# The S5 scan in two halves of 32 groups, with the outputs of the first half and the adaLN groups beside the second

## The chip, the core and the metric

The kernel runs on one core of one Trainium2 chip. The metric is the device time of one execution in microseconds, the median of several runs. Before the change it is 1851.8 us.

## The reference

One step of a diffusion backbone with two layers, for 128 context tokens and 512 latent tokens of width 1024. Layer 0 mixes tokens with windowed attention, layer 1 with a bidirectional S5 state-space layer; a SwiGLU channel mixer follows each. Shifts, scales and gates (adaLN) come from a conditioning vector through a matrix w_ada of 12288 columns in all. The change touches the S5 layer: 64 groups of 16 channels, one complex state of 64 numbers for each group and direction.

```python
def s5_direction(u, h0_re, h0_im, lam_re, lam_im, log_dt, b_re, b_im, c_re, c_im, reverse):
    a_re, a_im, bb_re, bb_im = s5_discretise(lam_re, lam_im, log_dt, b_re, b_im)
...
    def chunk(carry, u_blk):
        hr, hi = carry
        bu_r = jnp.einsum('ncgm,gpm->cngp', u_blk, bb_re)
        bu_i = jnp.einsum('ncgm,gpm->cngp', u_blk, bb_im)
        bu_r = bu_r.at[0].add(a_re * hr - a_im * hi)
        bu_i = bu_i.at[0].add(a_re * hi + a_im * hr)
        _, _, sr, si = lax.associative_scan(complex_linear_combine, (a_r, a_i, bu_r, bu_i), axis=0)
        y = jnp.einsum('cngp,gmp->ncgm', sr, c_re) - jnp.einsum('cngp,gmp->ncgm', si, c_im)
        return (sr[-1], si[-1]), y
...
def s5_mixer(h, h0_re, h0_im, w_in, ...):
    u = (h @ w_in).astype(jnp.float32).reshape(n, t, N_GROUPS, SSM_GROUP)
...
    y = y_f + y_b + d_skip.astype(jnp.float32).reshape(N_GROUPS, SSM_GROUP) * u
    y = jax.nn.gelu(y.reshape(n, t, SSM_WIDTH)).astype(h.dtype)
    val, gate = jnp.split(y @ w_glu, 2, -1)
    out = (val * jax.nn.sigmoid(gate)) @ w_out
```

## The kernel before

**Data.** The 640 tokens are 80 chunks of 8 (16 of context, 64 latent). Within a chunk everything is matrices: TensorE computes what a chunk adds to the state, and from the state that enters a chunk and the chunk's inputs its outputs. Only the states at the chunk borders are scanned. They lie in ST, [128 partitions, 82 slots, 2 (re, im), 64 groups]; partitions 0 to 63 hold the forward direction, 64 to 127 the backward one, whose chunks are stored in reverse. The groups go through TensorE in eight tiles T of eight groups (NB = 8).

**Steps of the S5 stage,** in order:

- Inputs, pe_ssm (L1686): for T = 0 to 7, 32 matmuls (L1697) of BT and U8 into PS. scan_inputs (L1741) copies them from PSUM into ST, the two forward views by ScalarE (L1747), the two backward ones by VectorE (L1749). There are views of 16 chunks (64x256) and of 64 chunks (64x1024).
- Scan, dve_ssm (L1801) on VectorE: 16 steps for context and latent tokens together, 48 for the rest of the latent ones. Each step is two multiplications (L1827 with AR, L1828 with AI) and two additions (L1830, L1832).
- Beside it, the adaLN groups 16 to 23 (the third part, 0 to 7 in the names of the change): SP loads 4 x 512 KB of w_ada into RAW (load_ada, L426), one slot as soon as ada_done says that the group before has used it; pe_ada (L560) does 16 matmuls (L572), act_rows (L582) copies them to ROWS, GpSimd stores ROWS to memory (L599). After the last one GpSimd loads MT with eight transfers (L607, the tail of pool_ada), from which pe_mods and dve_mods make the shifts and scales.
- Outputs: entering (L1752) copies the states that enter the chunks of a tile from ST to ENT, a ring of four: the two small views by ScalarE (L1759), the two large ones by VectorE (L1761). For a tile, TensorE does 16 matmuls with TOEP (L1717) and 32 with CPL and ENT (L1719); ScalarE copies the result to YC (L1785); TensorE transposes YC (L1732); ScalarE applies GELU into YIN (L1792). The transposes of tile b are issued behind the matmuls of tile b + 1 and use two pairs of banks by turns.
- CPL (1 MB) and TOEP (8 x 64 KB) of a tile are loaded from memory into two buffers, so those of tile T wait for y(T-2) (semaphore y_ps). load_outputs_matrices (L1676) on SP loads all of tiles 0 to 2 and half of TOEP after that; GpSimd loads the other half (POOL_TOEP = 3).
- Tail: the last transposes, FINS, then ScalarE copies YIN to XH (L1799), VectorE subtracts to XL (L1845), and the stage glu begins on TensorE (L491).

**What sets the order.** Each engine runs its own list in order and waits on semaphores. SP issues load_turn("glu", 0), then all adaLN loads, then the output matrices, then the rest of glu. GpSimd does the stores of U, pool_ada(3), then its part of TOEP. On ScalarE all act_rows come first, then ENT of tiles 0 to 3 once scan_done is set, and ENT of tile T + 4 right behind YC of tile T.

Of the kernel before, what the change touches and what calls it, by code (L numbers as in the profile page):

```python
# [143 lines left out]
def hybrid_step(nc, I, O):  # L144
    ctx = ExitStack()
    with ctx:
# [43 lines left out]
        AR, AI = sb("AR", [P, 2, GROUPS]), sb("AI", [P, 2, GROUPS])  # L190
# [81 lines left out]
        ST, st_end = place("ST", [P, TOK // CHUNK + 2, 2, GROUPS], at=common_end + 4 * KT * TOK)  # L272
# [9 lines left out]
        FIN, e = place("FIN", [GROUPS, 2, P], at=e)  # L282
# [308 lines left out]
        def pool_ada(part):  # L591

            g = nc.gpsimd
            layer, first, end, bank, c0 = ADA_PARTS[part]
            for group in range(GROUPS_IN[part - 1], GROUPS_IN[part]):
                g.wait_ge(rows_read, group + 1)
                at = SLOTS * P * group - MODQ * P * layer
                for s in range(2):
                    g.dma_start(M_SCR[layer, s][:, at:at + SLOTS * P], ROWS[s:P:QUAD, :]).then_inc(rows_out, 16)  # L599
# [850 lines left out]
        def dve_powers():  # L1450
# [212 lines left out]
        POOL_TOEP = 3  # L1663
# [12 lines left out]
        def load_outputs_matrices(sp):  # L1676

            sp.wait_ge(inc_ps, NB)
            for T in range(NB):
                if T >= 2:  # L1680
                    sp.wait_ge(y_ps, T - 1)
                sp.dma_start(CPL[:, T % 2].rearrange("p b r g n -> p b (r g n)"),
                             C_SCR[2 * T:2 * T + 2].rearrange("b p n -> p b n")).then_inc(cp_in[T % 2], 16)
                load_toep(sp, T, range(CHUNK if T < POOL_TOEP else 4), cp_in[T % 2])

        def pe_ssm(pe):  # L1686
            pe.wait_ge(psum_free, BASE["win"] + KT)
# [13 lines left out]
            pe.wait_ge(inc_a, 2 * NB)  # L1701
            pe.wait_ge(inc_v, 2 * NB)
            for group in range(GROUPS_IN[2], GROUPS_IN[3]):
                pe_ada(pe, group, 7)

            for T in range(NB + 1):
                if T < NB:
                    pe.wait_ge(cp_in[T % 2], 16 * sp_loads(T))
                    if T >= POOL_TOEP:
                        pe.wait_ge(toep_in[T % 2], 16 * 4 * sum(t >= POOL_TOEP for t in range(T % 2, T + 1, 2)))  # L1710
                    pe.wait_ge(ent_a, 2 * T + 2)
                    pe.wait_ge(ent_v, 2 * T + 2)
                    if T >= 2:
                        pe.wait_ge(y_ready, T - 1)
                    for g in range(8):
                        out = PS[0:NCHUNK, 2 * (T % 2) + g // 4, P * (g % 4):P * (g % 4) + P]
                        nc.tensor.matmul(out, U8[:, 8 * T + g, :], TOEP[:, T % 2, g, :], start=True, stop=False)  # L1717
                        for r in range(2):
                            ins = nc.tensor.matmul(out, ENT[:, T % 4, r, g, :], CPL[:, T % 2, g // 4, r, g % 4, :], start=False, stop=(r == 1))  # L1719
                    ins.then_inc(y_ps, 1)  # L1720
# [400 lines left out]
```

## Time and profile before

| | us |
|---|---|
| median of 3 runs | 1851.8 (1847.51 to 1856.19) |
| the profiled execution | 1850.16 |
| its span, first to last instruction | 1848.4 |
| TensorE busy (matmul) | 1692.4, 92% |
| VectorE busy | 963.3, 52% |
| ScalarE busy | 573.3, 31% |
| GpSimd busy | 252.4, 14% |
| granted TensorE clock, mean | 0.945 |

In the page's 40 slices of 46 us the row of TensorE reads 9 nearly everywhere and 8, 9, 9, 6, 5 in slices 20 to 24, with its clock at 9, 6, 6, 7, 9 there. The clock is told as a share of 2.4 GHz: 1.00 is that level and 0.50 is 1.2 GHz. The share of DMA is the mean over the core's 16 DMA engines and can read above 1 in a short stretch.

### The profile page before, as it was taken

The numbers are of one execution on the slowest core, as the hardware profiler recorded it, in microseconds if no ns is written. First come the engines' busy times: TensorE is split into PE (matmuls) and PEld (weight loads), VectorE is DVE, ScalarE is ACT, GpSimd is POOL, SyncE is SP. The second block draws the span as 40 slices with busy tenths as digits, with TensorE's granted clock in tenths as the row PEclk, the third lists the DMA queues.
The fourth block names the chain that finished last, engine by engine and source line by source line (L and its number), as shares of the span: only waits on it lengthen the run. The fifth ranks groups of instructions, "written<-read, shape, count | busy, mean of one in ns | idle before, by whom it ended". The sixth has DMA issues, their size and how long they took to land. (4 is left out here: it accounts for less than half of the span.)

```text
span 1848.4 us, 29536 instructions
## 1 busy us (share of the span) xinstructions
PE 1692.4 (92%) x11660; PEld 1558.7 (84%) x11660; DVE 963.3 (52%) x1732; ACT 573.3 (31%) x906; POOL 252.4 (14%) x257
## 2 busy tenths in 40 slices
PE   4996897979999999999899658999989999999996
PEld 2993345979999999999899118999989999999996
DVE  1427665787653675365954893232673232332338
ACT  3225554343222222222543113332253212221221
POOL 0000122222531153111022014000000000000000
PEclk8997999989999999999896679999989999999998
DMA  9422563313443344333266477232123322222212
GB/s 309 108 85 71 207 224 76 77 46 103 131 122 94 107 133 121 93 97 107 58 186 202 168 222 198 59 94 87 46 69 92 90 71 67 79 80 69 63 52 57
DMA packets 267743, 204.35 MB, mean 111 GB/s; under 512 B 27000, under 2 KB 232816, under 8 KB 267632
## 3 DMA queue, kind: packets, MB, share of 16 engines
q1 hardware_dynamic: 235776, 160.09, 29.6%
q10 hardware_dynamic: 25040, 29.70, 5.1%
q0 software_dynamic: 6816, 12.99, 3.0%
q8 instruction: 81, 1.33, 0.3%
q14 instruction: 30, 0.25, 0.0%
HBM read 178.10 MB, written 24.64 MB: 110 GB/s over the span
## 5 line engine op out<-in xcount | busy, mean ns | idle before, releaser
L491 PE MATMUL PS<-XH,WH 128*128 128x320 f32 x2112 | 487.8, 312 | 20.5 <-DVE XL L1029 7.8
L491 PE MATMUL PS<-XL,WH 128*128 128x320 f32 x2112 | 485.2, 311 | 0.0
L491 PE MATMUL PS<-XH,WL 128*128 128x320 f32 x2112 | 484.6, 311 | 0.0
L491 PEld LDWEIGHTS PS<-XH,WH 128*128 128x128 f32 x2112 | 356.4, 190 | 22.1 <-issue 10.6
L456 ACT ACTIVATE WH<-RAW 128x1024 fp32r<-128x1024 f32 x188 | 198.4, 1057 | 557.0 <-PE PS L491 555.7
L491 PEld LDWEIGHTS PS<-XL,WH 128*128 128x128 f32 x2112 | 356.9, 190 | 0.0
L491 PEld LDWEIGHTS PS<-XH,WL 128*128 128x128 f32 x2112 | 356.7, 190 | 0.0
L710 DVE TENSOR_TENSOR HT<-PS,GT 128x640 f32<-128x640 f32 x52 | 42.9, 824 | 420.0 <-PE PS L491 417.9
L461 DVE TENSOR_TENSOR WL<-RAW,WH 128x1024 fp32r<-128x1024 f32 x188 | 245.9, 1333 | 3.8 <-ACT WH L456 2.8
L491 PE MATMUL PS<-HH,WH 128*128 128x320 f32 x832 | 191.1, 311 | 0.0
L491 PE MATMUL PS<-HH,WL 128*128 128x320 f32 x832 | 189.9, 309 | 0.0
L491 PE MATMUL PS<-HL,WH 128*128 128x320 f32 x832 | 189.8, 309 | 0.0
L491 PEld LDWEIGHTS PS<-HH,WH 128*128 128x128 f32 x832 | 139.8, 188 | 0.5
L491 PEld LDWEIGHTS PS<-HL,WH 128*128 128x128 f32 x832 | 139.7, 188 | 0.0
L491 PEld LDWEIGHTS PS<-HH,WL 128*128 128x128 f32 x832 | 139.2, 188 | 0.0
L572 PE MATMUL PS<-RAW,SC 128*32 128x512 f32 x336 | 92.7, 714 | 36.0 <-DMA RAW<-in_w_ada 32.6
L803 DVE SCALAR_TENSOR_TENSOR X<-PS,MODS,X 128x64 f32 (+3 forms) x112 | 38.3, 401 | 132.8 <-PE PS L491 132.8
L572 PEld LDWEIGHTS PS<-RAW,SC 128*32 128x32 f32 x336 | 16.4, 120 | 102.1 <-issue 49.9
L687 ACT ACTIVATE GT<-PS 128x640 f32<-128x640 f32 x52 | 36.6, 705 | 205.7 <-PE PS L491 200.9
L828 DVE SCALAR_TENSOR_TENSOR X<-PS,MODS,X 128x64 f32<-128x64 f32 (+3 forms) x112 | 38.2, 401 | 44.2 <-PE PS L491 44.0
L1561 POOL TENSOR_TENSOR BP<-BB,POWX 128x512 f32<-128x512 f32 x16 | 17.0, 1062 | 319.1 <-DMA b_scratch<-BP 263.9
L1322 PE MATMUL PS<-IDENT,S 128*128 128x128 f32 x240 | 38.3, 297 | 18.4 <-DVE S L1237 11.1
(257 smaller groups left out, 1789.5 us busy)
## 6 DMA issues: line engine op xcount, KB each, us to landing
RAW<-in_ffn_w SPq DMA_DIRECT2D x120, 512.0 KB
RAW<-in_w_ada SPq DMA_DIRECT2D x84, 512.0 KB
c_scratch<-G ACTq DMA_DIRECT2D x32, 256.0 KB, 3.4
b_scratch<-BP ACTq DMA_DIRECT2D x16, 512.0 KB, 2.6
RAW<-in_ssm_w_glu SPq DMA_DIRECT2D x16, 512.0 KB
CPL<-c_scratch SPq DMA_DIRECT2D x8, 1024.0 KB, 5.5
ADA<-in_w_ada SPq DMA_DIRECT2D x12, 512.0 KB
RAW<-in_ffn_w SPq DMA_DIRECT2D x16, 384.0 KB
```

The source lines that it names most:

```text
L456: nc.scalar.activation(WH[:, u], RAW[:, u], ACT.Copy).then_inc(hi_ready, 1)
L461: nc.vector.tensor_tensor(WL[:, u], RAW[:, u], WH[:, u].bitcast(F32), ALU.subtract).then_inc(lo_ready, 1)
L491: ins = nc.tensor.matmul(PS[:, 2 * u + h, 0:HALF], w[:, u, k, :], m[:, k, HALF * h:HALF * h + HALF], start=start, stop=stop)
L572: ins = nc.tensor.matmul(PS[QUAD * u:QUAD * u + QUAD, bank, :], SC[:, 2 * u + k, :], ADA_BUF[group if group < GROUPS_IN[0] else 0][:, u, k ...
L687: nc.scalar.activation(by_half(GT[:, c, :]), halves(4 * c), func).then_inc(silu_done, 1)
L710: nc.vector.tensor_tensor(by_half(HT[:, c, :]), halves(4 * c + 2), by_half(GT[:, c, :]), ALU.mult).then_inc(psum_free, 2)
L803: ins = nc.vector.scalar_tensor_tensor(out=dst, in0=src, scalar=col[:, s:s + 1], in1=dst, op0=ALU.mult, op1=ALU.add)
L828: ins = v.scalar_tensor_tensor(out=dst, in0=src, scalar=col[:, s:s + 1], in1=dst, op0=ALU.mult, op1=ALU.add)
L1322: ins = nc.tensor.transpose(PS[:, 4 + j % 2, P * k:P * k + P], S[:, 4 * (t % 2) + j, P * k:P * k + P], IDENT[:, :])
L1561: pchain.link(g.tensor_tensor(out[0], bb[0], pw[0], ALU.mult))
```

## The change

ST gets a dimension for two halves of 32 groups (tiles 0 to 3 and 4 to 7), and AR and AI become one constant ARI. A scan step becomes one multiplication that makes both products and two additions, for one half at a time: half 0 waits for the inputs of tiles 0 to 3, half 1 for all. Since VectorE is scanning by then, ScalarE makes all four copies into ST for tiles 4 to 7 and all four copies into ENT for tiles 0 to 3. The output tiles 0 to 3 and the adaLN groups are put in one order by hand, OUTPUT_ORDER for TensorE and GpSimd, ACT_ORDER for ScalarE and sp_ssm for SP. The transposes use one pair of banks (4 and 5) in place of two, and tile T's wait for the GELU of tile T - 1.

```diff
-        AR, AI = sb("AR", [P, 2, GROUPS]), sb("AI", [P, 2, GROUPS])
+        HG = GROUPS // 2
+        ARI = sb("ARI", [P, 2, 2, 2, HG])
...
-        ST, st_end = place("ST", [P, TOK // CHUNK + 2, 2, GROUPS], at=common_end + 4 * KT * TOK)
+        ST, st_end = place("ST", [P, TOK // CHUNK + 2, 2, 2, HG], at=common_end + 4 * KT * TOK)
...
-        SC1, e = place("SC1", [P, 2, 2, GROUPS], at=e)
-        SC2, e = place("SC2", [P, 2, 2, GROUPS], at=e)
+        SC1, e = place("SC1", [P, 2, 2, 2 * HG], at=_e)
...
-            pool_ada(3)
-            for T in range(POOL_TOEP, NB):
+            for kind, n in OUTPUT_ORDER:
+                if kind == "ada":
+                    pool_rows(3, GROUPS_IN[2] + n)
+                elif n + 2 < 6:
+                    load_toep(g, n + 2, range(4, CHUNK), toep_in[n % 2])
+                if (kind, n) == ("ada", 7):
+                    pool_columns(3)
+            for T in (6, 7):
                 load_toep(g, T, range(4, CHUNK), toep_in[T % 2])
...
-        POOL_TOEP = 3
+        POOL_TOEP = 2
...
+        def load_third(sp, n):
+            layer, col = divmod(ADA_SECOND + SLOTS * n, MODQ)
+            w = I["w_ada"][layer].rearrange("(u k p) n -> u p k n", p=P, u=SLOTS)
+            for u in range(SLOTS):
+                if n:
+                    sp.wait_ge(ada_done, ADA_SECOND + SLOTS * (n - 1) + u + 1)
+                else:
+                    sp.wait_ge(hi_ready, ADA_THIRD_AT - SLOTS + 1 + u)
+                    sp.wait_ge(lo_ready, ADA_THIRD_AT - SLOTS + 1 + u)
+                sp.dma_start(RAW[:, u].rearrange("p k m -> p (k m)").rearrange("p (k n) -> p k n", k=2),
+                             w[u][:, :, P * col:P * col + SLOTS * P]).then_inc(raw_in[u], 64)
+        def load_output_matrices(sp, T):
+            if T >= 2:
+                sp.wait_ge(y_ps, T - 1)
+            else:
+                sp.wait_ge(inc_ps, NB)
+            sp.dma_start(CPL[:, T % 2].rearrange("p b r g n -> p b (r g n)"),
+                         C_SCR[2 * T:2 * T + 2].rearrange("b p n -> p b n")).then_inc(cp_in[T % 2], 16)
+            load_toep(sp, T, range(CHUNK if T < POOL_TOEP else 4), cp_in[T % 2])
+        def sp_ssm(sp):
+            load_third(sp, 0)
+            load_output_matrices(sp, 0)
+            load_third(sp, 1)
+            load_output_matrices(sp, 1)
+            load_third(sp, 2)
+            load_third(sp, 3)
+            for T in range(2, 6):
+                load_output_matrices(sp, T)
+                if T + 2 < 8:
+                    load_third(sp, T + 2)
+            for T in range(6, NB):
+                load_output_matrices(sp, T)
+        OUTPUT_ORDER = [("ada", 0), ("ada", 1), ("ada", 2), ("y", 0), ("ada", 3), ("y", 1), ("ada", 4), ("y", 2), ("ada", 5),
+                        ("y", 3), ("ada", 6), ("ada", 7)] + [("y", T) for T in range(4, 8)]
+        def inputs_by(T):
+            return 2 * (T + 1) + 2 * max(T - 3, 0), 2 * min(T + 1, 4)
+        def pe_outputs(pe, T):
+            pe.wait_ge(cp_in[T % 2], 16 * sp_loads(T))
+            if T >= POOL_TOEP:
+                pe.wait_ge(toep_in[T % 2], 16 * 4 * sum(t >= POOL_TOEP for t in range(T % 2, T + 1, 2)))
+            pe.wait_ge(ent_a, entered_by(T)[0])
+            if T >= 4:
+                pe.wait_ge(ent_v, entered_by(T)[1])
+            if T >= 2:
+                pe.wait_ge(y_ready, T - 1)
+            for g in range(8):
+                out = PS[0:NCHUNK, 2 * (T % 2) + g // 4, P * (g % 4):P * (g % 4) + P]
+                nc.tensor.matmul(out, U8[:, 8 * T + g, :], TOEP[:, T % 2, g, :], start=True, stop=False)
+                for r in range(2):
+                    ins = nc.tensor.matmul(out, ENT[:, T % 4, r, g, :], CPL[:, T % 2, g // 4, r, g % 4, :], start=False, stop=(r == 1))
+            ins.then_inc(y_ps, 1)
+        def pe_output_transposes(pe, b):
+            pe.wait_ge(y_ready, b + 1)
+            if b:
+                pe.wait_ge(gelu_done, b)
+            for t in range(CHUNK):
+                ins = nc.tensor.transpose(PS[:, 4 + t // 4, NCHUNK * (t % 4):NCHUNK * (t % 4) + NCHUNK],
+                                          YC[:, t, :], IDENT[0:NCHUNK, 0:NCHUNK])
+            ins.then_inc(yt_ps, 1)
+        def entered_by(T):
+            return 4 * min(T + 1, 4) + 2 * max(T - 3, 0), 2 * max(T - 3, 0)
 
...
-                    pe.wait_ge(inc_a, 2 * T - 2)
-                    pe.wait_ge(inc_v, 2 * T - 2)
+                    pe.wait_ge(inc_a, inputs_by(T - 2)[0])
+                    pe.wait_ge(inc_v, inputs_by(T - 2)[1])
...
+            pe.wait_ge(inc_a, inputs_by(NB - 1)[0])
+            pe.wait_ge(inc_v, inputs_by(NB - 1)[1])
+            for kind, n in OUTPUT_ORDER:
+                if kind == "ada":
+                    pe_ada(pe, GROUPS_IN[2] + n, 7)
+                else:
+                    pe_outputs(pe, n)
+                    if n:
+                        pe_output_transposes(pe, n - 1)
+            pe_mods(pe, 3)
+            pe_output_transposes(pe, NB - 1)
...
+        ACT_ORDER = [("rows", 0), ("rows", 1), ("ent", 0), ("rows", 2), ("ent", 1), ("yc", 0), ("rows", 3), ("ent", 2), ("yc", 1),
+                     ("gelu", 0), ("rows", 4), ("ent", 3), ("yc", 2), ("gelu", 1), ("rows", 5), ("yc", 3), ("gelu", 2), ("rows", 6),
+                     ("rows", 7)] + [(kind, T + d) for T in range(4, NB) for kind, d in (("ent", 0), ("yc", 0), ("gelu", -1))] + [
+                     ("gelu", NB - 1)]
...
-                scan_inputs(a, T, scan_views()[0:2], inc_a)
+                scan_inputs(a, T, scan_views()[0:2 if T < 4 else 4], inc_a)
...
+            for kind, n in ACT_ORDER:
+                if kind == "rows":
+                    act_rows(GROUPS_IN[2] + n, 7)
+                elif kind == "ent":
+                    if n in (0, 4):
+                        a.wait_ge(scan_done, 1 + n // 4)
+                    entering(a, n, entering_views() if n < 4 else entering_views()[0::2], ent_a)
+                elif kind == "yc":
+                    a.wait_ge(y_ps, n + 1)
...
+                    a.wait_ge(yt_ps, n + 1)
+                    a.activation(by_half(YIN[:, n, :]), halves(4), ACT.Gelu_apprx_tanh).then_inc(gelu_done, 1)
...
+        def scan_views_of(half):
+            both = ST[:, 0:2 * (CCH + 1), half].rearrange("p (a s) r g -> p a s (r g)", s=CCH + 1)
+            one = ST[:, :, half].rearrange("p s r g -> p s (r g)")
+            return both, one
+        def run(half, trips, first, n, count0):
+            v = nc.vector
+            both, one = scan_views_of(half)
+            with loop(v, trips) as i:
+                for u in range(16):
+                    c = count0 + 3 * 16 * i + 3 * u
+                    s = first + 16 * i + u
+                    if n == 2:
+                        last = both[:, :, bass.ds(s - 1, 1), :].rearrange("p a s n -> p (a s) n")
+                        now = both[:, :, bass.ds(s, 1), :].rearrange("p a s n -> p (a s) n")
+                    else:
+                        last, now = one[:, bass.ds(s - 1, 1)], one[:, bass.ds(s, 1)]
+                    t = SC1[:, 0:n]
+                    v.tensor_tensor(t, last.unsqueeze(2).to_broadcast([P, n, 2, 2 * HG]),
+                                    ARI[:, half].rearrange("p t r g -> p t (r g)").unsqueeze(1).to_broadcast([P, n, 2, 2 * HG]),
+                                    ALU.mult).then_inc(scan_t, 1)
+                    v.wait_ge(scan_t, c + 1)
+                    v.tensor_tensor(now, now, t[:, :, 0], ALU.add).then_inc(scan_t, 1)
+                    t = t.rearrange("p n t (r g) -> p n t r g", r=2)
+                    now = now.rearrange("p n (r g) -> p n r g", r=2)
+                    v.wait_ge(scan_t, c + 2)
+                    v.tensor_tensor(now, now, t[:, :, 1, ::-1, :], ALU.add).then_inc(scan_t, 1)
+                    v.wait_ge(scan_t, c + 3)
...
-            for T in range(NB):
+            for half in range(2):
+                v.wait_ge(inc_a, inputs_by(4 * half + 3)[0])
+                v.wait_ge(inc_v, inputs_by(4 * half + 3)[1])
+                c = 3 * LCH * half
+                run(half, CCH // UN, 1, 2, c)
+                run(half, (LCH - CCH) // UN, 2 * CCH + 2, 1, c + 3 * CCH)
+                v.tensor_copy(FINS[:, :, HG * half:HG * half + HG], ST[:, CCH, half]).then_inc(scan_done, 1)
+            for T in range(4, NB):
                 entering(v, T, entering_views()[1::2], ent_v)
```

## Rows read from the trace of the kernel before

**Rows 1.** Timeline of TensorE (start us, us, engine line op, count, idle before with its releaser)

```profile
1021.87 3.64 PE L572 MATMUL PS<-RAW,SC 128*32 128x512 f32 x16 [2.43 <-ACT ST L1747]
...
1029.72 6.80 PE L572 MATMUL PS<-RAW,SC 128*32 128x512 f32 x16 [4.21 <-DMA RAW<-in_w_ada]
...
1104.70 0.69 PE L1717 MATMUL PS<-TOEP,U 128*80 128x128 f32 x2 [6.49 <-DVE ENT L1761]
...
1122.53 0.71 PE L1717 MATMUL PS<-TOEP,U 128*80 128x128 f32 x2 [3.62 <-DMA TOEP<-k_scratch]
...
1130.42 0.72 PE L1732 MATMUL PS<-IDENT,YC 80*128 80x80 f32 x8
...
1138.99 0.42 PE L1717 MATMUL PS<-TOEP,U 128*80 128x128 f32 x2 [2.06 <-DMA TOEP<-k_scratch]
...
1144.27 0.72 PE L1732 MATMUL PS<-IDENT,YC 80*128 80x80 f32 x8
...
1164.66 0.72 PE L1732 MATMUL PS<-IDENT,YC 80*128 80x80 f32 x8
...
1170.18 0.87 PE L491 MATMUL PS<-XH,WH 128*128 128x320 f32 x2 [2.62 <-DVE XL L1845]
```

**Rows 2.** Timeline of VectorE, three places of the scan

```profile
1021.87 0.42 DVE L1827 TENSOR_TENSOR SC<-ST,AR 128x256 f32<-128x256 f32 x1
...
1023.00 0.42 DVE L1832 TENSOR_TENSOR ST<-ST,SC 128x256 f32<-128x256 f32 x1
1023.46 0.43 DVE L1827 TENSOR_TENSOR SC<-ST,AR 128x256 f32<-128x256 f32 x1
...
1070.14 0.29 DVE L1827 TENSOR_TENSOR SC<-ST,AR 128x128 f32<-128x128 f32 x1
...
1070.92 0.29 DVE L1832 TENSOR_TENSOR ST<-ST,SC 128x128 f32 x1
1071.24 0.29 DVE L1827 TENSOR_TENSOR SC<-ST,AR 128x128 f32<-128x128 f32 x1
...
1101.67 0.23 DVE L1839 COPY FINS<-ST 128x128 f32<-128x128 f32 x1 [0.21 <-DVE ST L1832]
```

**Rows 3.** Groups by form, VectorE, 970 to 1175 (busy us, mean ns of one)

```profile
L944 DVE TENSOR_SCALAR MODS<-MODS 128x16 f32<-128x16 f32 x2 | 0.3, 174 | 0.1
```

**Rows 4.** Timelines of VectorE and ScalarE, copies into ST for tiles 3 and 7

```profile
991.41 2.33 DVE L1749 COPY ST<-PS 64x256 f32<-64x256 f32 x2 [6.82 <-PE PS L1697]
...
1019.47 2.30 ACT L1747 ACTIVATE ST<-PS 64x256 f32<-64x256 f32 x2 [4.48 <-PE PS L1697]
```

**Rows 5.** Groups by form of ScalarE and VectorE, 970 to 1175, then ScalarE's timeline

```profile
L1747 ACT ACTIVATE ST<-PS 64x1024 f32<-64x1024 f32 x8 | 15.4, 1928 | 0.0
...
L1761 DVE COPY ENT<-ST 64x1024 f32<-64x1024 f32 x16 | 21.5, 1342 | 15.8 <-PE PS L1719 15.5
...
1137.03 1.02 ACT L1785 ACTIVATE YC<-PS 80x1024 f32<-80x1024 f32 x1 [2.65 <-PE PS L1732]
1138.08 1.33 ACT L1759 ACTIVATE ENT<-ST 64x256 f32<-64x256 f32 x2
1139.43 0.70 ACT L1792 ACTIVATE YIN<-PS 128x640 f32<-128x640 f32 x1
```

**Rows 6.** Stretches: length, busy us of PE, PEld, DVE, ACT, POOL, PEclk, DMA share, GB/s

```profile
1029.70:1091.00 61.30, 40.72 (x96) 7.12 (x96) 56.55 (x200) 3.58 (x6) 6.64 (x12) 0.70 0.59 203
...
1095.00:1105.00 10.00, 3.21 (x14) 0.80 (x15) 9.36 (x28) 3.57 (x6) 1.11 (x2) 0.78 1.11 287
...
1122.50:1127.70 5.20, 5.17 (x24) 5.17 (x25) 0.00 (x0) 0.88 (x2) 0.00 (x0) 0.50 0.98 215
...
1130.60:1144.40 13.80, 11.74 (x114) 11.62 (x113) 5.38 (x4) 6.11 (x8) 7.26 (x8) 1.00 0.89 229
```

**Rows 7.** Timeline of GpSimd, and the summary of line 607 (durations in ns, min/median/max)

```profile
1107.04 9.03 POOL L607 DMA_DIRECT2D MT<-m_scratch  x8 [6.81 <-DMA m_scratch<-ROWS]
...
L607 POOL DMA_DIRECT2D MT<-m_scratch x24: 487/498/1478, 250.8 to 1114.6; - x24
```

More of the change, by code:

```diff
@@ L591, in pool_ada, with pool_rows, pool_columns @@
         def pool_ada(part):
+            for group in range(GROUPS_IN[part - 1], GROUPS_IN[part]):
+                pool_rows(part, group)
+            pool_columns(part)
+        def pool_rows(part, group):
             g = nc.gpsimd
             layer, first, end, bank, c0 = ADA_PARTS[part]
[L595 to L599, printed above, removed]
+            g.wait_ge(rows_read, group + 1)
+            at = SLOTS * P * group - MODQ * P * layer
+            for s in range(2):
+                g.dma_start(M_SCR[layer, s][:, at:at + SLOTS * P], ROWS[s:P:QUAD, :]).then_inc(rows_out, 16)
+        def pool_columns(part):
+            g = nc.gpsimd
+            layer, first, end, bank, c0 = ADA_PARTS[part]
             g.wait_ge(rows_out, 32 * (GROUPS_IN[part] - GROUPS_IN[0]))
@@ L1699, in pe_ssm @@
                 ins.then_inc(inc_ps, 1)
[L1701 to L1720, printed above, removed]
-                if T:
-                    b = T - 1
-                    if T == NB:
-                        pe.wait_ge(gelu_done, NB - 2)
-                        pe_mods(pe, 3)
-                        pe.wait_ge(mods_read, 4)
-                    pe.wait_ge(y_ready, b + 1)
-                    pe.wait_ge(rows_read, GROUPS_IN[3])
-                    if b >= 2:
-                        pe.wait_ge(gelu_done, b - 1)
-                    for t in range(CHUNK):
-                        ins = nc.tensor.transpose(PS[:, 4 + 2 * (b % 2) + t // 4, NCHUNK * (t % 4):NCHUNK * (t % 4) + NCHUNK],
-                                                  YC[:, t, :], IDENT[0:NCHUNK, 0:NCHUNK])
-                    ins.then_inc(yt_ps, 1)
@@ L1801, in dve_ssm @@
         def dve_ssm():
             v = nc.vector
-            v_link(v.memset(ST[:, 0, :, :], 0.0))
-            v_link(v.tensor_copy(ST[:, CCH + 1, :, :], H0[:, :, :]))
-            for T in range(NB):
+            v_link(v.memset(ST[:, 0], 0.0))
+            v_link(v.tensor_copy(ST[:, CCH + 1], H0[:, :, :].rearrange("p r (h g) -> p h r g", h=2)))
+            for T in range(4):
                 scan_inputs(v, T, scan_views()[2:4], inc_v)
-            v.wait_ge(inc_a, 2 * NB)
-            v.wait_ge(inc_v, 2 * NB)
@@ L1836, in dve_ssm @@
-            UN = 16
-            c = run(CCH // UN, 1, 2, 0)
-            run((LCH - CCH) // UN, 2 * CCH + 2, 1, c)
-            v.tensor_copy(FINS[:, :, :], ST[:, CCH, :, :]).then_inc(scan_done, 1)
-            for T in range(NB):
+            UN = 16
+            for half in range(2):
[5 more added lines that the diff above has]
+                v.tensor_copy(FINS[:, :, HG * half:HG * half + HG], ST[:, CCH, half]).then_inc(scan_done, 1)
@@ L1929, in _ @@
                     load_turn(sp, name, 0)
[L1930 to L1931 removed]
+                    sp_ssm(sp)
                     for i in range(1, COUNT[name] // SLOTS):
```

65 lines of the change are left out of this document (11 added, 54 removed).

## The prediction

> **What bounds the kernel now.** I read the page's slices first: TensorE is busy for nine tenths nearly everywhere, and its clock and busy share fall together in one place, between 970 and 1170 us. That is the S5 layer, the only stretch that the change touches, so its length is what counts. The rest of the kernel after it (glu, wout, the second feed-forward) starts when the stage glu starts, at 1170.2 [rows 1].
>
> Inside it there are three parts, which the timelines show. Up to 1021.9 the eight input tiles go from TensorE to ST. Then VectorE scans alone for 79.8 us, from 1021.87 to 1101.67 [rows 2]. Beside that scan TensorE runs the eight adaLN groups of the third part, each waiting for its weights (the idle time stands in brackets) [rows 1]. Then come the eight output tiles and the tail to 1170.2: y0 starts at 1104.70, released by the copies into ENT, the last output transposes but one stand at 1164.66, and glu starts 5.5 us later. So the present path is scan (80), outputs (60), tail (5.5), and the groups are hidden under the scan: the wait of y0 names ENT, not the weights.
>
> **The scan.** Before, a step has two multiplications that don't wait for each other and two additions. With both streams (256 columns) a step takes 1023.46 − 1021.87 = 1.59 us, with one (128 columns) 1071.24 − 1070.14 = 1.10 us [rows 2]. 16 × 1.59 + 48 × 1.10 = 78.2; the remaining 1.6 us are the turns of the loops. After, one multiplication has as many columns as one of the old ones (half the groups, both products at once), and the two additions have half of them; each waits for the one before. The spacing of two dependent operations is 0.46 us at 256 columns and 0.32 us at 128 [rows 2]. Of 64 columns there is no row. The bounds are 0.32 (no cheaper than 128) and about 0.20 (the 16-column operation of 0.174 us [rows 3] plus the 0.03 by which spacing exceeds the 0.29 us of a 128-column operation). The same slope from 256 to 128 columns gives 0.26, which I take. A step is 0.46 + 2 × 0.32 = 1.10 with both streams and 0.32 + 2 × 0.26 = 0.84 with one; half a scan is 16 × 1.10 + 48 × 0.84 + 1.6 = 59.5 us, two halves are 119. The change thus makes the scan itself 39 us longer, and buys two things with that.
>
> First, half 0 starts when tiles 0 to 3 are in ST, at 991.41 + 2.33 = 993.7 [rows 4], 28 us ahead of the old start. It ends near 1053.6, and half 1, following on the same engine, near 1113.5 with the copy of FINS. That is 12 us later than the old end. Second, only four output tiles are left behind that end. The old eight took 60 us, 7.5 each, so at first sight some 30 − 12 = 18 us are won. The next three parts eat most of it.
>
> **Input tiles on ScalarE.** For tiles 4 to 7 ScalarE now makes all four copies: two of them took 2.33 us [rows 4], four take about 4.7 to 5. TensorE gives a tile every (1019.47 − 991.41) / 4 = 7.0 us there, so only the last one shows: the first adaLN group starts near 1024.5 and not at 1021.87. Nothing on the path depends on that, since half 1 starts at 1053.9.
>
> **First half of the outputs, beside the second scan.** ENT of tiles 0 to 3 now falls to ScalarE alone: two copies of 256 columns, 1.33 together, and two of 1024, of which ScalarE has no row from ST. The bounds for one are 1.34 (VectorE's) and 1.93 (ScalarE's own copy of 1024 from PSUM) [rows 5]; I take 1.9, the same engine. A tile is 5.1 us, so y0 starts near 1053.8 + 5.1 = 1059. The engine has idled before, and a y tile after such an idle took 1122.53 to 1130.42, 7.9 us, against 1138.99 to 1144.27, 5.3 us; the granted clock was 0.50 (the level of 1.2 GHz) for the first 5.2 us of the slow one [rows 1, 6]. So y0 ends near 1066.9 and the fourth group (index 3) near 1070.5 (3.64 us as the first group took).
>
> From there an adaLN group and an output tile alternate until group 7. For one such pair TensorE needs 3.6 + 5.3 + 0.7 (transposes) = 9.6 us at the high clock, and 2.6 more if one stretch at the low clock falls into each pair: 12.2. The DMA engines need, per group of weights, 61.3 × 0.59 / 6 = 6.0 us of a full engine set, and per tile of output matrices 13.8 × 0.89 / 2 = 6.1 [rows 6], 12.1 together, or 11 at the share of 1.11 that they reach when both kinds queue. Before, the two kinds of loads lay one behind the other in time; now SP queues them alternately: tile T's matrices wait for y(T−2) and stand ahead of a group's weights in SP's queue, and those weights are issued only when the group before has been computed. Nothing hides this: both resources want about 12 us a pair, which I take. GpSimd has the same order, rows out before its part of the matrices, and lies inside it. Four pairs after 1070.5 group 7 ends near 1118.5 (1114.5 if a pair takes 11). Before, the groups were done ahead of the scan's end; now the last one ends behind it, and y4 stands behind that group on TensorE and ENT of tile 4 behind its ROWS copy on ScalarE: 3.58 / 6 = 0.6 [rows 6] and 1.33 [rows 5], 2.1 us with the handing over (0.1 a wait). y4 starts near 1120.6.
>
> **Second half of the outputs.** Here the new order on ScalarE costs. Before, ENT of tile T+4 was made right after YC of tile T, tiles ahead. Now it reads ent T, yc T, gelu T−1, ent T+1: y(T+1) waits for a chain that only starts when the transposes behind y(T) are done. From rows: YC, ENT and YIN (in another order) take 1137.03 to 1140.13, 3.1 us [rows 5]. TensorE idles 3.1 us ahead of y5, y6 and y7. Is the clock then low? After a wait of 2.06 it was not, after 2.62 (start of glu, 0.87 us for a pair of matmuls at first) and 3.62 it was [rows 1, 6]. 3.1 lies between rows that both show the low clock, so I take 7.9 us for each of these. From y4 to the start of glu: 5.3 + 3 × (0.7 + 3.1 + 7.9) + 6.3 = 46.7 us, where 6.3 is the old tail of 5.5 and 0.8 for the last transposes, which now share one pair of banks and wait for the GELU of tile 6. The matrices of tile 6 are asked for at y4's end and took 1138.99 − 1130.42 = 8.6 us before [rows 1]; y6 starts 15.5 us after it, so they are hidden, as are those of tile 7 (issued at y5's end).
>
> GpSimd issues its part of tile 6 only behind the eight loads of MT (pool_columns). These took 9.03 us before, behind a wait of 6.81 for the rows, while the same loads took 0.498 each in the median of all 24 [rows 7]. From 1118.5 the sum is 0.6 for ROWS, 2 × 0.55 for its stores (6.64 / 12 [rows 6]), 6.8, 9.0 and 8.6 for the matrices: 1144.6, against y6's start near 1141.4: up to 3 us late if the loads are again slow, in time if they take 4 us. The Trainium skill, SBUF — State Buffer, "SBUF: two separate sides", says that VectorE's fp32 SBUF-to-SBUF copies lock GpSimd out of writing its descriptors. This agrees with the 9.03 us, which lie beside VectorE's ENT copies; by that rule the loads, which would come after 1126 when those copies are over, take 4 us and y6 is not late. The sum goes without a wait here, and the 3 us belong to the range.
>
> **Sum.** Glu starts at 1120.6 + 46.7 = 1167.3 against 1170.2: 2.9 us are won. The profiled execution took 1850.2 us (span 1848.4 and 1.8 around it) and lies 1.6 below the median of 1851.8; 2.9 below each is 1847.3 and 1848.9. I forecast 1848.
>
> **Rivals.** A, high clock in the tail (chance 0.22): TensorE's clock stays up across waits of 3.1 us. For it: the wait is short of the 3.62 that was seen low. Against: 2.62 ahead of glu was low. It takes away 3 × 2.6: glu at 1159.5, 1840 to 1841.
>
> B, the pairs are not bound (0.12): the loads overlap better, a pair takes 10 us, group 7 ends at 1110.5, and y4 waits for scan and ENT instead (1113.5 + 2.7 + 0.1). Glu at 1163, 1844; with the high clock 1836. For it: the share of DMA was 0.59 beside the groups. Against: the matrices alone already bring it to 0.89.
>
> C, the slower one (0.14): the low clock through all pairs. A group then takes 6.8 us [rows 1], as most groups do now, and a pair 6.8 + 7.9 + 0.7 = 15.4. Group 7 ends at 1073.7 + 61.6 = 1135, glu starts at 1184, and the kernel takes 1864. For it: the groups now run at 0.70 of the clock [rows 6]. Against: y tiles fill the waits that brought it down. It decides from a pair of 12.7 us on; above that the kernel is slower than before.
>
> D, small operations are no cheaper (0.10), so the change doesn't buy what it cuts: at 0.32 for 64 columns a step is 0.96 and a half 65.3 us. Scan 1 ends at 1125, y4 starts at 1128, glu at 1174.7: 1855. For it: 128 columns cost 0.32 where 256 cost 0.46, so a fixed part is large. Against: the 16-column row of 0.174.
>
> **How the numbers follow.** The forecast has 0.42 and its own range is 1843 to 1853 (pair of 11 to 12.5 us, ENT copies of 1.34 to 1.93, MT up to 3 us). Over all cases 1836 (B with the high clock) to 1861 leaves out most of C's upper half and little else. About 0.5%, 9 us, is what a measurement can tell from no change: faster than 1842.5 are nearly all of A, half of B and a little of the forecast, 0.34; above 1861 lie half of C and the end of D, 0.13; the rest is 0.53.
>
> **What would show it.** Scan: operations of 64 columns at 0.23 us and 0.26 apart, two stretches of near 60 us, the first from 994, the second ending near 1114. Pairs: group 7's matmuls ending near 1118, DMA share near 1 from 1067 to 1115. Tail: ahead of y5, y6 and y7 TensorE idle 3.1 us, released by ScalarE's ENT, and granted clock 0.50 behind each. The forecast is wrong if group 7 ends before the scan (B), if those three tiles take 5.3 us (A), or if y6 waits for TOEP.

## The result, and the profile after

The changed kernel takes 1857.8 us (median of 17 runs), the kernel before 1852.7 in as many runs beside it. The ratio is 1.0029, with a 95% interval of 1.0015 to 1.0043: the change makes the kernel slower by some 5 us. The forecast was 1848, a gain of 3. The time lies inside the wide range of 1836 to 1861, but above the forecast's own 1843 to 1853, and the kernel moved the other way.

The profiled execution after has a span of 1863.0 us, 14.6 more than the one before. Not all of that is the change. The copy of tile 3 into ST starts at 997.53 in place of 991.41 [rows 4], and nothing ahead of it was changed; from the start of glu to the end it is 680.0 against 678.2 us. Such shifts of up to 9 us ahead of the S5 stage turn up among all the profiled executions below. I therefore compare one length: **from the start of VectorE's copy of tile 3 into ST to the first matmul of glu.** It was 178.8 us before (1170.18 − 991.41) and is 185.5 after (1182.98 − 997.53), 6.7 more. To compare with the clock times of the prediction, subtract 6.1 from those of after.

VectorE after, in its timeline: the start of half 0, one step of the two-stream part, one of the one-stream part, the ends of both halves:

```profile
997.53 2.36 DVE L1808 COPY ST<-PS 64x256 f32<-64x256 f32 x2 [7.47 <-PE PS L1779]
...
1001.10 0.43 DVE L1883 TENSOR_TENSOR SC<-ST,ARI 128x256 f32<-128x256 f32 x1
1001.56 0.29 DVE L1887 TENSOR_TENSOR ST<-ST,SC 128x128 f32<-128x128 f32 x1
1001.88 0.29 DVE L1891 TENSOR_TENSOR ST<-ST,SC 128x128 f32<-128x128 f32 x1
1002.21 0.42 DVE L1883 TENSOR_TENSOR SC<-ST,ARI 128x256 f32<-128x256 f32 x1
...
1030.60 0.29 DVE L1883 TENSOR_TENSOR SC<-ST,ARI 128x128 f32<-128x128 f32 x1
1031.05 0.23 DVE L1887 TENSOR_TENSOR ST<-ST,SC 128x64 f32 x1 [0.15 <-DVE SC L1883]
1031.31 0.23 DVE L1891 TENSOR_TENSOR ST<-ST,SC 128x64 f32 x1
1031.57 0.29 DVE L1883 TENSOR_TENSOR SC<-ST,ARI 128x128 f32<-128x128 f32 x1
...
1065.72 0.20 DVE L1909 COPY FINS<-ST 128x64 f32<-128x64 f32 x1 [0.21 <-DVE ST L1891]
...
1132.37 0.20 DVE L1909 COPY FINS<-ST 128x64 f32<-128x64 f32 x1 [0.21 <-DVE ST L1891]
```

A half takes 65.7 us (999.99 to 1065.72) where 59.5 were forecast. The two-stream step is 1.11 where 1.10 was forecast. The one-stream step is 0.97 in place of 0.84, and the difference stands in brackets: VectorE idles 0.15 us between the multiplication and the first addition. The old step [rows 2] had no idle time there, since its second multiplication ran in that place.

TensorE after, in its timeline, from group 0 to glu (L572 are the adaLN groups, L1749 begins an output tile, L1760 are transposes):

```profile
1029.57 3.64 PE L572 MATMUL PS<-RAW,SC 128*32 128x512 f32 x16 [4.77 <-ACT ST L1806]
...
1071.09 0.68 PE L1749 MATMUL PS<-TOEP,U 128*80 128x128 f32 x2 [15.23 <-ACT ENT L1818]
1078.38 1.92 PE L572 MATMUL PS<-RAW,SC 128*32 128x512 f32 x16
...
1088.89 3.18 PE L572 MATMUL PS<-RAW,SC 128*32 128x512 f32 x4 [2.63 <-DMA RAW<-in_w_ada]
1093.81 1.05 PE L572 MATMUL PS<-RAW,SC 128*32 128x512 f32 x2 [1.74 <-DMA RAW<-in_w_ada]
1095.18 3.34 PE L572 MATMUL PS<-RAW,SC 128*32 128x512 f32 x10 [0.33 <-DMA RAW<-in_w_ada]
...
1127.14 6.77 PE L572 MATMUL PS<-RAW,SC 128*32 128x512 f32 x16 [3.84 <-DMA RAW<-in_w_ada]
1136.07 0.42 PE L1749 MATMUL PS<-TOEP,U 128*80 128x128 f32 x2 [2.16 <-ACT ENT L1818]
1143.01 0.72 PE L1760 MATMUL PS<-IDENT,YC 80*128 80x80 f32 x8
1146.96 0.69 PE L1749 MATMUL PS<-TOEP,U 128*80 128x128 f32 x2 [3.23 <-issue]
1153.77 0.72 PE L1760 MATMUL PS<-IDENT,YC 80*128 80x80 f32 x8
1157.72 0.69 PE L1749 MATMUL PS<-TOEP,U 128*80 128x128 f32 x2 [3.23 <-issue]
1165.95 0.72 PE L1760 MATMUL PS<-IDENT,YC 80*128 80x80 f32 x8
1169.89 0.42 PE L1749 MATMUL PS<-TOEP,U 128*80 128x128 f32 x2 [3.22 <-issue]
1176.83 0.72 PE L1760 MATMUL PS<-IDENT,YC 80*128 80x80 f32 x8
...
1182.98 0.87 PE L491 MATMUL PS<-XH,WH 128*128 128x320 f32 x2 [2.62 <-DVE XL L1915]
```

Read it in three stretches. **Up to y0** TensorE waits 15.23 us for ENT of tile 0, hence for half 0. **From group 3's end (1080.30) to group 7's (1133.91)** TensorE does groups 4 to 7 and the three output tiles y1 to y3, and SP and GpSimd load the weights of four groups and the matrices of four tiles (2 to 5). I keep calling this four pairs: they take 53.6 us, 13.4 each, and the idle time names RAW, the weights from memory. The old waits named RAW too [rows 1], but then a scan stood beside them that ended later; now group 7 ends 1.5 us behind the second scan, and y4 waits 2.16 us more for ROWS and ENT on ScalarE. **Behind y4** there is the same idle time of 3.23 us ahead of y5, y6 and y7. The tail from y4 to glu is 46.9 us.

The same three stretches in the table by stretch (length, busy us of PE, PEld, DVE, ACT, POOL, granted clock, DMA share, GB/s):

```profile
1080.30:1133.90 53.60, 41.07 (x232) 21.52 (x232) 40.13 (x156) 18.80 (x19) 11.69 (x22) 0.84 0.94 275
...
1146.90:1153.80 6.90, 6.84 (x49) 6.87 (x50) 0.00 (x0) 0.00 (x0) 0.00 (x0) 0.77 0.53 115
1157.70:1166.00 8.30, 8.28 (x49) 8.30 (x50) 0.00 (x0) 0.00 (x0) 0.00 (x0) 0.63 1.17 251
```

The DMA engines are at 0.94 through all pairs, against 0.59 beside the old groups [rows 6]; 53.6 × 0.94 / 4 = 12.6 us of them a pair. The bytes fit: 53.6 us at 275 GB/s are 14.7 MB, four times 2.1 MB of weights and 1.6 MB of matrices. The clock is part of the time low behind each wait of 3.2 us.

### The profile page after: what moved, and what is told of

Its sections match the earlier page's. It is cut to its first block and busy times, and to the rows that moved or that the text cites. A ratio compares the mean times of both kernels' runs of the same rounds, so it can differ in the third digit from the quotient of the medians.

```text
span 1863.0 us, 29772 instructions
## 1 busy us (share of the span) xinstructions
PE 1697.3 (91%) x11660; PEld 1566.9 (84%) x11660; DVE 970.7 (52%) x1845; ACT 597.8 (32%) x922; POOL 247.3 (13%) x261
## 5 line engine op out<-in xcount | busy, mean ns | idle before, releaser
L491 PEld LDWEIGHTS PS<-XH,WH 128*128 128x128 f32 x2112 | 357.1, 190 | 24.7 <-issue 12.6
L572 PE MATMUL PS<-RAW,SC 128*32 128x512 f32 x336 | 87.2, 685 | 34.9 <-DMA RAW<-in_w_ada 29.3
L572 PEld LDWEIGHTS PS<-RAW,SC 128*32 128x32 f32 x336 | 15.1, 116 | 92.7 <-DMA RAW<-in_w_ada 47.4
L604 POOL DMA_DIRECT2D m_scratch<-ROWS x40 | 24.6, 617 | 223.9 <-ACT ROWS L589 223.9
```

Source lines behind the costliest of these rows:

```text
L491: ins = nc.tensor.matmul(PS[:, 2 * u + h, 0:HALF], w[:, u, k, :], m[:, k, HALF * h:HALF * h + HALF], start=start, stop=stop)
L572: ins = nc.tensor.matmul(PS[QUAD * u:QUAD * u + QUAD, bank, :], SC[:, 2 * u + k, :], ADA_BUF[group if group < GROUPS_IN[0] else 0][:, u, k ...
```

## The experiments

My theory after the comparison: three waits make the change what it is. (1) The one-stream step carries 0.13 us that come from the loop's registers and not from the arithmetic. (2) ScalarE's order puts ENT of tile T+1 behind YC and GELU. (3) The pairs are bound by loads, and two more groups could be done in the idle time before y0. The rival to all is that each such wait only hides the next one, so that the split into halves has nothing to give. All ratios are to the kernel before on the same chip. A length comes from one profiled execution. In the five kernels with several runs its change against the kernel before agrees with what the ratio gives to within 2 us, so differences of 1 us between lengths say nothing.

### The scan without its loop

```diff
-            with loop(v, trips) as i:
+            for i in range(trips):
```

> The changed kernel with its scan written out: the 48 one-stream steps of each half carry fixed slot numbers in place of numbers from the loop's register. In the changed kernel the 48 steps, which stand in a loop of three turns, take 0.97 us, with VectorE idle 0.15 us between the multiplication and the first addition, and the 16 two-stream steps, which stand in no loop, show no such idle time. Theory A (work on registers for addresses and wait values holds up VectorE's sequencer): the idle time is gone, a step takes 0.84 us, a half 59.5 in place of 65.7, y0 starts 6 us earlier, group 7 follows it by 6, and the kernel is 6 us faster than the changed one, a ratio to the kernel before of about 1.000. Theory B (a short operation's result is simply late for the next one): the step stays at 0.97 and the ratio at 1.003.

Ratio 0.9999 (0.9982 to 1.0016). The length from tile 3 to glu is 177.5 us, 8.0 less than in the changed kernel. The first addition of the one-stream steps in the groups by form (busy us, mean ns | idle time before it), in the changed kernel:

```profile
L1887 DVE TENSOR_TENSOR ST<-ST,SC 128x64 f32 x96 | 21.7, 226 | 15.4 <-DVE SC L1883 15.4
```

The same group of the kernel without the loop:

```profile
L1887 DVE TENSOR_TENSOR ST<-ST,SC 128x64 f32<-128x64 f32 x96 | 21.6, 225 | 3.3
```

The duration is the same and the idle time falls from 15.4 to 3.3 us over the 96 steps. Theory A holds, B falls. A half takes 58.4 us (1001.75 to 1060.10), 7.4 less: 48 steps of 0.85 in place of 0.97, and the turns of the loop. y0 starts 66.2 us behind tile 3 in place of 73.6. Not every operation with a slot from the register is late: the second addition has one too, waits for the operation right ahead of it, and starts 0.03 us behind its end (1031.28 and 1031.31 in the rows above). Only the first addition, the first operation of a step that uses the step's new slot, is late. What is done for it in the 0.15 us, the arithmetic on the register or the handling of the wait, no run here separates; writing the loop out took both away.

### ENT ahead of YC and GELU

```diff
-                     ("rows", 7)] + [(kind, T + d) for T in range(4, NB) for kind, d in (("ent", 0), ("yc", 0), ("gelu", -1))] + [
-                     ("gelu", NB - 1)]
+                     ("rows", 7), ("ent", 4)] + [(kind, T + d) for T in range(4, NB) for kind, d in (("ent", 1), ("yc", 0), ("gelu", -1))
+                     if T + d < NB] + [("gelu", NB - 1)]
```

> The changed kernel with one new order on ScalarE behind group 7: ENT of tile T+1 stands ahead of YC and GELU in place of behind them. Theory: the 3.2 us for which TensorE idles ahead of y5, y6 and y7 are this order's, and the low clock behind them too. Then y5 follows y4 at once, y6 and y7 wait for their matrices alone (8.6 us from the end of y4 and y5), and from y4's start to the start of glu 33 us pass in place of 46.9: 14 us less, a ratio to the kernel before of 0.995. Rival (the loads of tiles 6 and 7 or the MT transfers end last as soon as that wait is gone): y6 starts as late as now, the gain is under 5 us and the ratio above 1.000.

Ratio 0.9967 (0.9953 to 0.9982): this one edit turns the loss into a gain. The tail in TensorE's timeline:

```profile
1133.57 0.49 PE L1749 MATMUL PS<-TOEP,U 128*80 128x128 f32 x2 [2.17 <-ACT ENT L1818]
1140.51 0.72 PE L1760 MATMUL PS<-IDENT,YC 80*128 80x80 f32 x8
1146.30 0.72 PE L1760 MATMUL PS<-IDENT,YC 80*128 80x80 f32 x8
1149.16 0.45 PE L1749 MATMUL PS<-TOEP,U 128*80 128x128 f32 x2 [2.14 <-DMA TOEP<-k_scratch]
1154.47 0.72 PE L1760 MATMUL PS<-IDENT,YC 80*128 80x80 f32 x8
1155.36 0.45 PE L1749 MATMUL PS<-TOEP,U 128*80 128x128 f32 x2 [0.17 <-DMA TOEP<-k_scratch]
1160.66 0.72 PE L1760 MATMUL PS<-IDENT,YC 80*128 80x80 f32 x8
...
1166.81 0.87 PE L491 MATMUL PS<-XH,WH 128*128 128x320 f32 x2 [2.62 <-DVE XL L1915]
```

y5 follows y4 without a line of idle time, y6 waits 2.14 us for TOEP, and a tile takes 5.3 us behind y4. From y4 to glu 33.2 us pass, as the theory said, against 46.9. The rival is out by its number: y6 starts 15.6 us behind y4's start here and 21.7 in the changed kernel.

### Two groups ahead of y0

```diff
-        OUTPUT_ORDER = [("ada", 0), ("ada", 1), ("ada", 2), ("y", 0), ("ada", 3), ("y", 1), ("ada", 4), ("y", 2), ("ada", 5),
-                        ("y", 3), ("ada", 6), ("ada", 7)] + [("y", T) for T in range(4, 8)]
+        OUTPUT_ORDER = [("ada", 0), ("ada", 1), ("ada", 2), ("ada", 3), ("ada", 4), ("y", 0), ("y", 1), ("ada", 5), ("y", 2), ("ada", 6),
+                        ("y", 3), ("ada", 7)] + [("y", T) for T in range(4, 8)]
```

ScalarE's list and SP's loads follow the same order.

> The changed kernel with adaLN groups 3 and 4 computed ahead of y0, beside the first half of the scan, and their weights loaded ahead of the matrices of tile 2; three groups are left behind y0 in place of five. Theory: 15 us of idle TensorE and 10 us of idle DMA before y0 are used, and group 7 ends some 20 us earlier than in the changed kernel. y4 then waits for the second scan and for its ENT alone, and as that scan ended only 1.5 us ahead of group 7, the kernel gains 1 to 2 us and no more. Rival (scan not binding): y4 starts more than 5 us earlier.

The single run took 1856.8 us, and the length is 184.9 us, 0.6 less than in the changed kernel, which is no difference. TensorE's timeline behind y3:

```profile
1107.90 1.90 PE L572 MATMUL PS<-RAW,SC 128*32 128x512 f32 x10 [0.18 <-DMA RAW<-in_w_ada]
1127.35 0.69 PE L1750 MATMUL PS<-TOEP,U 128*80 128x128 f32 x2 [17.55 <-DVE ENT L1821]
```

Group 7 ends 119.8 us behind tile 3 in place of 136.4, and y4 then waits 17.55 us for the second scan. Group 7 is 16.6 us earlier (20 were expected), and that is worth nothing as long as that scan takes 65.7. The rival falls.

### An eighth of the output matrices for tiles 2 to 5

```diff
+            few = 1 if 2 <= T < 6 else 8
-            sp.dma_start(CPL[:, T % 2].rearrange("p b r g n -> p b (r g n)"),
+            sp.dma_start(CPL[:, T % 2].rearrange("p b r g n -> p b (r g n)")[:, :, 0:P * few],
...
-                eng.dma_start(TOEP[GCH * t:GCH * t + GCH, T % 2, :, :], src).then_inc(loaded, 16)
+                eng.dma_start(TOEP[GCH * t:GCH * t + GCH, T % 2, 0:few, :], src[:, 0:few, :]).then_inc(loaded, 16)
```

> The changed kernel with an eighth of the output matrices moved for tiles 2 to 5 (the same transfers, each with an eighth of the bytes; the rest of CPL and TOEP is left as tiles 0 and 1 had it). It leaves out data that the outputs need, so the outputs of these tiles are others. Theory: from group 3 to group 7 a pair of group and tile takes 13.4 us because the DMA engines carry both loads; without the matrices a pair falls to 10 or less and group 7 ends 12 us or more earlier, with the kernel itself only 1 to 3 us faster, since the scan ends then. Rival (TensorE and the order of the lists set the pair): it stays above 12.

This kernel leaves out data that the outputs need, and only its times count. From group 3's end to group 7's 41.3 us pass in place of 53.6: a pair takes 10.3 us in place of 13.4. Table by stretch, this kernel:

```profile
1079.60:1120.90 41.30, 35.37 (x232) 20.64 (x232) 30.61 (x121) 18.79 (x19) 10.67 (x21) 0.96 0.68 221
```

The share of DMA falls from 0.94 to 0.68, and TensorE's clock rises from 0.84 to 0.96: its idle time falls from 12.5 to 5.9 us, its busy time from 41.1 to 35.4. So 3 of the 13.4 us come from the bytes of the matrices beside the weights, directly or by the clock. What sets the other 10.3, of which TensorE is busy for 8.8, this run doesn't show. The length is 184.3, 1.1 less than in the changed kernel and again no difference, with 13.80 us of idle time ahead of y4, released by ENT from the scan: a second witness that scan and pairs end together in the changed kernel. The single run took 1863.7 us, 1.1 less than the profiled execution of the changed kernel (1864.8).

### Controls on the kernel before

```diff
-                with loop(v, trips) as i:
+                for i in range(trips):
```

> The kernel before with its scan written out, the slots fixed, in place of a loop of three turns for the one-stream steps. Theory A (what the loop's registers cost is hidden as long as a step's four operations fill more time than the sequencer needs): a one-stream step stays at 1.10 us, and only the turns of the loop go, 1 to 1.5 us of the scan's 79.8. Theory C (the registers cost the old scan as much as the new one): the step falls towards 0.95 and the scan by 7 us.

The scan takes 76.0 us (1023.96 to 1099.97) in place of 79.8, 3.8 less where 1 to 1.5 were expected: the one-stream step is 1.05 and not 1.10 (1070.45 to 1071.50). That lies between the numbers of theory A (1.10) and theory C (0.95, a scan 7 us shorter) and bears out neither. The rest of the gain is the turns. The length is 174.7, 4.1 less than before, in a single run of 1849.5 us. Two rows of the kernel before show where the step's 0.05 us are:

```profile
1070.35 0.28 DVE L1828 TENSOR_TENSOR SC<-ST,AI 128x128 f32<-128x128 f32 x1
1070.59 0.29 DVE L1830 TENSOR_TENSOR ST<-ST,SC 128x128 f32 x1
```

The first addition starts 0.24 us behind the second multiplication's start, and 0.20 with fixed slots (1070.66 and 1070.86). It waits for the first multiplication, which ended at 1070.43 [rows 2], so it starts 0.16 us behind that end, and the second multiplication fills this time.

```diff
-                        v.tensor_tensor(t1, last, ar, ALU.mult).then_inc(scan_t, 1)
-                        v.tensor_tensor(t2[:, :, ::-1, :], last, ai, ALU.mult).then_inc(scan_t, 1)
-                        v.wait_ge(scan_t, c + 1)
-                        v.tensor_tensor(now, now, t1, ALU.add).then_inc(scan_t, 1)
-                        v.wait_ge(scan_t, c + 3)
-                        v.tensor_tensor(now, now, t2, ALU.add).then_inc(scan_t, 1)
+                        v.tensor_tensor(t, last.unsqueeze(2).to_broadcast([P, n, 2, 2 * GROUPS]),
+                                        ARI[:, :].rearrange("p t r g -> p t (r g)").unsqueeze(1).to_broadcast([P, n, 2, 2 * GROUPS]),
+                                        ALU.mult).then_inc(scan_t, 1)
+                        v.wait_ge(scan_t, c + 1)
+                        v.tensor_tensor(now, now, t[:, :, 0], ALU.add).then_inc(scan_t, 1)
...
+                        v.tensor_tensor(now, now, t[:, :, 1, ::-1, :], ALU.add).then_inc(scan_t, 1)
```

> The kernel before with the three-operation step alone: one multiplication of 256 columns (512 with both streams) and two additions of 128 (256), all 64 groups at once, in the old loop. Theory: a one-stream step is 0.46 + 2 x 0.32 = 1.10 us, as the four operations took, unless the registers hold it up (up to 0.1 more); a two-stream step 0.72 + 2 x 0.46 = 1.64 in place of 1.59. The scan stays within 2 us of 79.8, so the lengthening of the changed kernel's scans (131 us in all) comes from the halves, not from the form of the step. Rival (the form of the step is at fault): the scan takes over 85 us.

My theory fell here. The scan takes 87.3 us (1021.18 to 1108.44), the rival's "over 85", and the length from tile 3 to glu is 184.7, 5.9 more than before; the single run took 1856.7 us. One step:

```profile
1070.71 0.43 DVE L1825 TENSOR_TENSOR SC<-ST,ARI 128x256 f32<-128x256 f32 x1
1071.29 0.29 DVE L1829 TENSOR_TENSOR ST<-ST,SC 128x128 f32 x1 [0.15 <-DVE SC L1825]
1071.62 0.29 DVE L1833 TENSOR_TENSOR ST<-ST,SC 128x128 f32 x1
1071.94 0.43 DVE L1825 TENSOR_TENSOR SC<-ST,ARI 128x256 f32<-128x256 f32 x1
```

The 0.15 us stand at the same place, though the multiplication is now 0.43 us long in place of 0.29. So it is no floor on the time from one operation's start to the next, which a longer multiplication would have filled. It comes behind the multiplication's end each time. The old four-operation step has the same 0.16 us between the end of the multiplication and the addition that waits for it, but with the second multiplication running there, so the kernel before shows no idle time.

### Two and three edits together

> The changed kernel with the scan written out and ENT ahead, the groups left where they are. Theory: group 7 ends 9 us behind the second scan and sets y4; the part from tile 3's copy to glu is that of the run with the scan alone, 177.5, less the 13.9 that ENT ahead gave: 164, a ratio to the kernel before of 0.992. What lies between this run and the one with all three edits is the price of the groups behind y0 once the scan no longer hides it, 4 to 6 us.

Ratio 0.9939 (0.9918 to 0.9959), length 167.0 us where 164 were expected. Group 7 ends 11.3 us behind the second scan where 9 were expected, 2 us later behind y0 than with the scan alone (64.4 against 62.4), and y6 and y7 wait 2.23 and 1.13 us for TOEP.

> The changed kernel with all three edits: scan written out, ENT ahead on ScalarE, groups 3 and 4 ahead of y0. Counted from the start of tile 3's copy to ST to the start of glu, this part took 178.8 us before, 185.5 in the changed kernel, 177.5 with the scan alone, 172.6 with ENT alone, 184.9 with the groups alone. Theory: the second scan ends 12 to 13 us earlier than in the run with groups ahead alone, y4 waits for it and nothing else, and 34 us later glu starts: 158 to 160 us, 19 to 21 less than before, a ratio of 0.989. Rival (the edits' gains are the same time counted twice): no better than the best single one, 172 us and a ratio of 0.997.

Ratio 0.9884 (0.9862 to 0.9906), 1830.5 us: 21 us faster than the kernel before and the best version of this study. The length is 155.7 us, 2 to 4 less than expected, since the two halves lose 15.6 us and not 12 to 13. VectorE's timeline, the end of the second scan:

```profile
1115.93 0.19 DVE L1910 COPY FINS<-ST 128x64 f32<-128x64 f32 x1
```

TensorE's timeline, group 7, y4 and glu:

```profile
1114.29 1.92 PE L572 MATMUL PS<-RAW,SC 128*32 128x512 f32 x16
1118.53 0.42 PE L1750 MATMUL PS<-TOEP,U 128*80 128x128 f32 x2 [2.31 <-ACT ENT L1819]
...
1152.42 0.87 PE L491 MATMUL PS<-XH,WH 128*128 128x320 f32 x2 [2.62 <-DVE XL L1916]
```

The second scan ends 119.2 us behind tile 3 and group 7 119.5: both were shortened, and neither waits for the other. Alone the groups were worth 0.6 us; on top of the other two edits they are worth 11.3 (167.0 to 155.7), where 4 to 6 were expected: both lengths missed, in opposite directions. The rival, that gains are counted twice, is out. Not all of the 23.1 us of length won belong to the halves: the kernel before has 4.1 of its own to win by writing its loop out, and against that kernel (174.7) 19 us are left.

## Why the prediction was wrong

The path was the forecast one, and the sum failed in two terms: the one-stream step of the scan and the pair of group and tile. All times are in the clock of before (after less 6.1).

| step | forecast | measured | |
|---|---|---|---|
| one-stream step | 0.84 | 0.97 | first term |
| half 0 ends | 1053.6 | 1059.6 | +6.0 |
| four copies into ENT on ScalarE | 5.1 | 5.0 | |
| y0 starts | 1059 | 1065.0 | +6.0 |
| group 3 ends | 1070.5 | 1074.2 | +3.7 |
| pair of group and tile | 12 | 13.4 | second term |
| group 7 ends | 1118.5 | 1127.8 | +9.3 |
| y4 starts | 1120.6 | 1130.0 | +9.4 |
| idle ahead of y5, y6, y7 | 3.1 each | 3.23 each | |
| y4 to glu | 46.7 | 46.9 | |
| glu starts | 1167.3 | 1176.9 | +9.6 |

**The first term that failed** is "a step is 0.32 + 2 × 0.26". The two spacings behind an addition were right to 0.01 (0.26 each). The spacing behind the multiplication was taken from the old loop, 0.32 from an addition to the multiplication behind it; it is 0.45. In no old row does the first addition of a step wait for the operation right ahead of it: it waited for the first multiplication, with the second in between. The bounds of 0.20 and 0.32 were put on the spacing behind operations of 64 columns, which came out at 0.26; the one behind the multiplication had no bounds at all. The cost of one *form* of wait was taken from another form. Rival D forecast nearly this length of a half, 65.3, for a reason that is refuted: operations of 64 columns take 0.226 us, as the slope from 256 to 128 said. At 1855 it came near the measured 1857.8 by luck.

**The second term** is the pair. I took 12, between 11 at a DMA share of 1.11 and TensorE's 12.2. The engines reached 0.94 over the whole stretch and not 1.11, and needed 12.6 us a pair in place of 12.1. The share of 1.11 was that of a stretch of 10 us; the lists of the changed kernel issue a tile's matrices only when a tile two earlier is done. The run with an eighth of the matrices shows that their bytes are part of the pair's time (10.3 without most of them).

"Four pairs" was also wrong for TensorE: between the ends of groups 3 and 7 stand four groups and only three output tiles, since groups 6 and 7 follow each other. From rows at a clock of 1.00 that is 4 × 1.92 + 3 × (5.3 + 0.7) = 25.7 us of work in 53.6. So "both resources want about 12 us a pair" held for the loads alone, and TensorE's 12.2 agreed with them by accident.

A smaller error of mine pulled the other way: I read the first group's 3.64 us as one at the high clock. In that stretch it is at 0.51, and group 3, with its weights ready and the clock at 1.00, took 1.92. That is most of the 2.3 us won back up to group 3's end; y0 took 7.3 in place of 7.9.

**What was right.** ENT on ScalarE, the order of ScalarE's list as the cost of the tail, and that the matrices of tiles 6 and 7 are hidden behind it. I gave y4 5.3 us and the other three 7.9, 29.0 in all; they took 6.9, 6.8, 8.2 and 6.9, 28.9 in all. The clock fell for part of each (0.77 in y5, 0.63 in y6) and not for a fixed 5.2 us, so rival A (no low clock) is out. That the sum came out is in part luck: y4 too stood at a clock of 0.75, behind an idle time of 2.16 us, where I had taken the high clock, and y5 and y7 took 1 us less than my 7.9. Rival C's pair of 15.4 didn't come. Groups 4 and 7 were busy for 7.5 and 6.8 us, as slow as that case had all of them, and group 6 for 6.2; but group 5 took 2.6, y1 to y3 took 5.3 to 5.5 and not 7.9, and the mean clock over the pairs was 0.84. The pair of 13.4 lies beyond C's turning point of 12.7, and C's rule, that above it the kernel is slower, held.

y6 didn't wait for the eight MT loads. They took 5.24 us, between my 4 and 9.03, for they began while VectorE's ENT copies still ran, and I had put them behind these. The wait for the rows ahead of them, which I carried over as 6.8 us, was 1.48. VectorE and GpSimd in the changed kernel, then GpSimd in the kernel with the scan and ENT edits, whose ENT copies had ended at 1122.5:

```profile
1132.47 8.47 DVE L1820 COPY ENT<-ST 64x1024 f32<-64x1024 f32 x8
...
1138.26 5.24 POOL L617 DMA_DIRECT2D MT<-m_scratch  x8 [1.48 <-DMA m_scratch<-ROWS]
```

```profile
1128.84 3.95 POOL L617 DMA_DIRECT2D MT<-m_scratch  x8 [1.47 <-DMA m_scratch<-ROWS]
```

In the changed kernel the three loads that began beside a copy took 0.64, 1.07 and 1.10 us, each until 0.1 us behind that copy's end, and the five after the copies 0.50 each. In the kernel before, six of the eight lay beside copies and took 1.17 to 1.48 us. With none beside a copy all eight take 3.95. The traces thus agree with the Trainium skill's rule of the descriptors (SBUF — State Buffer, "SBUF: two separate sides"), that a VectorE copy of fp32 within SBUF keeps GpSimd from writing them.

With a chance of 0.14 for C and 0.10 for D, 0.24 stood on slower outcomes, against 0.34 for a clear gain. What the forecast's likeliest case lacked was room on the upper side: its own range ended at 1853, since its pair went up to 12.5 us where 13.4 were measured, and the spacing behind the multiplication had no range.

## What to carry to other kernels

When one operation of an independent pair is merged into its partner, look at what the pair's second member was covering (here the 0.16 us between an operation's end and the start of the one that waits for it), and time a dependent step in exactly the new form. When work is split so that half of it starts early, write down each engine's list behind the last release and check that nothing for the next tile stands behind the finishing work of this one: here a copy of 1.3 us in the wrong place cost 14 us. And when one shortened path shows no gain, shorten the one that ends beside it before judging: the groups were worth 0.6 us alone and 11.3 with the rest.

## What the runs showed of the hardware that I had not expected

With the slots from a loop's register, the first addition of a scan step on VectorE, which waits for the multiplication right ahead of it, starts 0.15 us after that multiplication's end, and 0.03 with fixed slots; the gap is the same behind a multiplication of 0.29 and of 0.43 us. The second addition, with its slot from the register too, starts 0.03 us after the first one's end. A DMA that GpSimd issued beside a VectorE copy from SBUF to SBUF (ST to ENT) took until 0.1 us behind the copy's end, up to 1.6 us in place of 0.50; beside the operations of the scan it took 0.50 to 0.58. Sixteen fp32 matmuls of 32-row outputs and 512 columns took 1.92 us at a granted clock of 1.00 and 3.64 at 0.51 when their weights were ready, and 6.8 at 0.56 when a part came as it was needed.
